# Delta-rule inverses as two stacked 64x64 blocks, with the freed memory as two more places for streamed weights

**Profile.** How to read it: one execution, slowest core, us unless ns; L and a number is a source line. 1 busy time by engine, 2 the same in 40 slices (tenths; PEclk the granted TensorE clock), 3 DMA queues, 4 the chain that set the end, 5 groups by cost and what they waited for, 6 DMA issues and landing times.

```text
span 1001.1 us, 13349 instructions; the slowest of 8 cores (994.9 to 1001.1 us)
## 1 busy us (share of the span) xinstructions
PE 844.0 (84%) x5446; PEld 455.1 (45%) x5446; DVE 391.8 (39%) x778; ACT 234.4 (23%) x364; POOL 27.2 (3%) x59
## 2 busy tenths in 40 slices
PE   5999999999999999999999998666667676666665
PEld 4688767765656666666644333111212231111111
DVE  5677676665766777676574400000000000000001
ACT  5633221211212553444144111111111100000011
POOL 3000000000000000000000000000000000000000
PEclk9999999999999999999999999999999999999999
DMA  8884387586666676667999999999999999999996
GB/s 248 249 274 125 92 238 240 149 241 182 183 211 179 196 242 184 195 169 234 306 318 346 323 333 339 334 343 338 335 336 346 338 333 343 340 338 336 343 342 235
DMA packets 65793, 269.71 MB, mean 269 GB/s; under 512 B 8754, under 2 KB 23106, under 8 KB 44228
## 3 DMA queue, kind: packets, MB, share of 16 engines
q1 hardware_dynamic: 64420, 264.65, 82.5%
q0 software_dynamic: 1312, 4.21, 1.1%
HBM read 264.10 MB, written 4.73 MB: 269 GB/s over the span
## 4 chain that ended last, share of the span: by engine, by line
PE 48%; DMA 44%; DVE 6%; issue 1%; ACT 1%; SPq 1%; DVEq 0%; ACTq 0%
PE ps L913 23%; DMA w_raw<-w_stream_in 22%; DMA w_more<-w_stream_in 14%; PE ps L945 12%; DMA w_late<-w_stream_in 6%; PE ps L963 5%; PE ps L968 4%; DMA ks<-kv_scratch 1%; PE ps L954 1%; DVE act L1921 1%; DVE rstd L1934 1%; PE ps L1122 1%; DVE y_t L1546 1%; DVE w_lo L1537 1%; PE ps L1126 1%
## 5 line engine op out<-in xcount | busy, mean ns | idle before, releaser
L913 PE MATMUL ps<-act,w_hi 128*128 128x512 f32 x768 | 254.7, 413 | 11.4 <-DVE act L1921 10.5
L913 PEld LDWEIGHTS ps<-act,w_hi 128*128 128x128 f32 x768 | 140.9, 191 | 50.1 <-issue 19.6
L913 PE MATMUL ps<-act,w_lo 128*128 128x512 f32 x384 | 152.8, 398 | 0.0
L1866 DVE TENSOR_TENSOR x<-x,ps 64x512 f32<-64x512 f32 x4 | 2.8, 690 | 380.4 <-ACT x L1411 380.4
L945 PE MATMUL ps<-w_more,gate 128*64 128x512 f32 x248 | 61.6, 605 | 29.3 <-DMA w_more<-w_stream_in 29.3
L945 PE MATMUL ps<-w_raw,own_f 128*64 128x512 f32 x352 | 85.0, 600 | 0.0
L913 PEld LDWEIGHTS ps<-act,w_lo 128*128 128x128 f32 x384 | 73.1, 190 | 17.2
L945 PE MATMUL ps<-w_more,u_f 128*64 128x512 f32 x216 | 52.2, 605 | 30.8 <-DMA w_more<-w_stream_in 30.8
L945 PE MATMUL ps<-w_raw,u_f 128*64 128x512 f32 x208 | 50.7, 604 | 27.8 <-DMA w_raw<-w_stream_in 27.8
L1537 DVE TENSOR_TENSOR w_lo<-w_raw,w_hi 128x1024 fp32r<-128x1024 f32 x45 | 55.0, 1223 | 38.2 <-ACT w_hi L1210 37.9
L945 PE MATMUL ps<-w_raw,gate 128*64 128x512 f32 x184 | 45.5, 604 | 20.4 <-DMA w_raw<-w_stream_in 20.4
(11 more groups left out here) (311 smaller groups left out, 980.2 us busy)
## 6 DMA issues: line engine op xcount, KB each, us to landing
w_more<-w_stream_in SPq DMA_DIRECT2D x74, 1024.0 KB, 9.3
w_raw<-w_stream_in SPq DMA_DIRECT2D x129, 512.0 KB, 7.4
w_raw<-w_stream_in SPq DMA_DIRECT2D x64, 1024.0 KB, 9.1
w_late<-w_stream_in SPq DMA_DIRECT2D x18, 1024.0 KB, 9.1
w_early<-w_stream_in SPq DMA_DIRECT2D x18, 512.0 KB, 6.6
w_early<-w_stream_in SPq DMA_DIRECT2D x9, 1024.0 KB, 9.3
kv_scratch<-s_t POOLq DMA_DIRECT2D x16, 256.0 KB, 6.5
x_raw<-x_t_in SPq DMA_DIRECT2D x3, 1024.0 KB, 14.8
```

The source lines that it names most:

```text
L913: mm = nc.tensor.matmul(ps[:, bank, :], wt[:, SPLIT_INDEX[n] % SPLIT, w], a[:, k, :], start=first and kk == 0 and i == 0, stop=last and kk ...
```

**Timings so far.**

- median of 3 runs: 1006.75 us (1003.82 to 1007.56)
- the profiled execution: 1002.86 us, span of its slowest core 1001.1 us
- busy in the span: TensorE 844.0 us (84%), weight loads 455.1 us, VectorE 391.8 us, ScalarE 234.4 us
- DMA: 269.71 MB, 269 GB/s over the span; the slices from 525 us on show 306 to 346 GB/s, but for the last
- chain that ended last: TensorE 48%, DMA 44%, VectorE 6%
- granted TensorE clock: 0.997

**Task.**

```
h = rms_norm(x, attn_norm)
q|k|v, z, a, b, xb, yb, gates = split(h @ w_in)
o_gdn = gated_deltanet(conv+silu(q,k,v), z, a, b)   # 8 heads of 128; chunked delta rule
o_lru = rglru(conv(xb), yb)                          # linear recurrence over the tokens
merged = sigmoid(gate_gdn) * (o_gdn @ w_branch_gdn) + sigmoid(gate_lru) * (o_lru @ w_branch_lru)
x = x + merged @ w_out
x = x + relu(rms_norm(x, mlp_norm) @ w_up)^2 @ w_down
out = rms_norm(x, final_norm)

# one chunk of the delta rule, per head (L is strictly lower triangular):
#   v_new = (I + L)^-1 (beta v - beta e^g k S);   S = e^g_last S + k_dec^T v_new
```

**Patch.** The matrices of the inverse (xts, xs, prod, and the masks pairs and level) held two 64x64 blocks on the diagonal of a 128x128 tile per head, with zeros elsewhere. Now the two blocks stand one above the other in a 128x64 tile. Each product on them is made of one 64x64 product per block, rows 0 to 63 and 64 to 127. The corner of L is kept as a 64x64 tile and the two products that carry it into the second block compute that block alone. The temporary `lam` moves to memory that is reused. w_raw has 16 places instead of 14. The gate tile g7 now lies wholly beside x2 and x3, g0 wholly and the first half of g1 beside x4 and x5, the rest of g1 beside x6 and x7; `UNITS_END` is 7.5 instead of 9.0.

```diff
-RAW, SPLIT, LOOK = 14, 2, 1
+RAW, SPLIT, LOOK = 16, 2, 1
...
     ("x0 x1", "g4 g5"),
-    ("x2 x3", "g6 g7-"),
-    ("x4 x5", "-g7 g0"),
-    ("x6 x7", "g1-"),
-    ("", "-g1 g2 g3 l0 l1 l2 l3"),
+    ("x2 x3", "g6 g7"),
+    ("x4 x5", "g0 g1-"),
+    ("x6 x7", "-g1"),
+    ("", "g2 g3 l0 l1 l2 l3"),
 ]
-UNITS_END = 9.0
+UNITS_END = 7.5
...
-                    xts_of = [sb(f"xts{k}", [P, GH, P], where=units) for k in range(2)]
-                    xs, k_s, e_g, g_bc = decay, vnew, lt, prod_b
+                    xts_of = [sb(f"xts{k}", [P, GH, BLOCK], where=units) for k in range(2)]
+                    prod = sb("prod", [P, GH, BLOCK], where=units)
+                    xs = decay[:, 0:GH // 2, :].rearrange("p h (b t) -> p (h b) t", t=BLOCK)
...
+            def diagonal_blocks(out4, lhs, rhs):
+
+                for h in range(GH):
+                    for b in range(P // BLOCK):
+                        rows = slice(b * BLOCK, (b + 1) * BLOCK)
+                        stationary = lhs[rows, h, rows] if lhs is lt else lhs[rows, h, :]
+                        mm = nc.tensor.matmul(out4[rows, h, :], stationary, rhs[rows, h], start=True, stop=True)
+                return mm
+
+            def last_block(lhs, rhs, row0):
+
+                for h in range(GH):
+                    mm = nc.tensor.matmul(bank4(B_R)[BLOCK:, h, :], lhs[row0:row0 + BLOCK, h, :], rhs[row0:row0 + BLOCK, h, :],
+                                          start=True, stop=True)
+                return mm
...
-                    narrow_heads(p_half(), lt, half_of(xs[:, :, :], n)).then_inc(p_done, 1)
+                    diagonal_blocks(p_half(), lt, half_of(xs[:, :, :], n)).then_inc(p_done, 1)
...
-                        narrow_heads(x_half(), xts, prod_e).then_inc(xx_done, 1)
+                        diagonal_blocks(x_half(), xts, prod_e).then_inc(xx_done, 1)
...
-                        narrow_heads(bank4(B_XT, P // 2), prod, half_of(xts[:, :, :], n, 1)).then_inc(xx_done, 1)
+                        diagonal_blocks(bank4(B_XT, BLOCK // 2), prod, half_of(xts[:, :, :], n, 1)).then_inc(xx_done, 1)
...
-                    heads(bank4(B_R), xts, rhs).then_inc(xr_done, 1)
+                    diagonal_blocks(bank4(B_R), xts, rhs).then_inc(xr_done, 1)
...
-                    heads(bank4(B_R), ltm_last, vnew).then_inc(lxr_done, 1)
+                    last_block(ltm_last, vnew, 0).then_inc(lxr_done, 1)
...
-                    heads(bank4(B_R), xts, prod_b).then_inc(vnew_done, 1)
+                    last_block(xts, prod_b, BLOCK).then_inc(vnew_done, 1)
...
-                    chain.then(tt(xts[:, :, :], lt[:, :, :], all_heads(pairs[:, :]), ALU.mult))
-                    chain.then(tt(xts[:, :, :], all_heads(ident[:, :]), xts[:, :, :], ALU.subtract))
+                    for b in range(P // BLOCK):
+                        rows = slice(b * BLOCK, (b + 1) * BLOCK)
+                        paired = tt(xts[rows, :, :], lt[rows, :, rows], all_heads(pairs[rows, :], BLOCK), ALU.mult)
+                    chain.then(paired)
+                    chain.then(tt(xts[:, :, :], all_heads(fold[:, :], BLOCK), xts[:, :, :], ALU.subtract))
```

More of the change, by code:

```diff
@@ L47 @@
 DB = D // COLS
+BLOCK = P // 2
 LEVELS = [1 << n for n in range(1, 6)]
@@ L426, in build_program @@
         fin_ss, fin_r = sb("fin_ss", [P, 3]), sb("fin_r", [P, 1])
-        lam = sb("lam", [P, 6, HEADS])
         gb_tok = sb("gb_tok", [P, 2, CHUNKS, 2 * HEADS])
@@ L442, in build_program @@
         token_mask = sb("token_mask", [P, T // TO])
-        causal, pairs, level = sb("causal", [P, P]), sb("pairs", [P, P]), sb("level", [P, len(LEVELS), P // 2])
+        causal, pairs, level = sb("causal", [P, P]), sb("pairs", [P, BLOCK]), sb("level", [P, len(LEVELS), BLOCK // 2])
         w_ga, w_gx = sb("w_ga", [P, 2, P]), sb("w_gx", [P, 2, P])
@@ L472, in build_program @@
                     ab_par = sb("ab_par", [P, 4, HEADS], where=early)
+                    lam = sb("lam", [P, 6, HEADS], where=early)
                 with ExitStack() as units:
-                    decay, lt, prod, prod_b, kd, rhs, vnew = [
-                        sb(n, [P, GH, P], where=units)
-                        for n in ("decay", "lt", "prod", "prod_b", "kd", "rhs", "vnew")]
-                    xts_of = [sb(f"xts{k}", [P, GH, P], where=units) for k in range(2)]
-                    xs, k_s, e_g, g_bc = decay, vnew, lt, prod_b
+                    decay, lt, prod_b, kd, rhs, vnew = [
+                        sb(n, [P, GH, P], where=units) for n in ("decay", "lt", "prod_b", "kd", "rhs", "vnew")]
+                    xts_of = [sb(f"xts{k}", [P, GH, BLOCK], where=units) for k in range(2)]
+                    prod = sb("prod", [P, GH, BLOCK], where=units)
+                    k_s, e_g, g_bc = vnew, lt, prod_b
+                    xs = decay[:, 0:GH // 2, :].rearrange("p h (b t) -> p (h b) t", t=BLOCK)
                     state = sb("state", [P, GH, P], where=units)
-                    prod_e = sb("prod_e", [P, GH, P // 2], where=units)
-                    ltm_last = sb("ltm_last", [P, GH, P], where=units)
+                    prod_e = sb("prod_e", [P, GH, BLOCK // 2], where=units)
+                    ltm_last = sb("ltm_last", [BLOCK, GH, BLOCK], where=units)
                     attn, qd = [sb(n, [P, GH, TO], where=units) for n in ("attn", "qd")]
@@ L495, in build_program @@
         x1_tok = x1[:, :, :].rearrange("p b t -> p (b t)")
+        level_b = zs[:, :, :].rearrange("p h t -> p (h t)")[:, 0:len(LEVELS) * BLOCK // 2].rearrange("p (n c) -> p n c", n=len(LEVELS))
         ps = ctx.enter_context(nc.psum_tensor("ps", [P, 8, T], F32))
@@ L533, in build_program @@
         kk_done, vt_done, kt_done, ks_done = sem("kk_done"), sem("vt_done"), sem("kt_done"), sem("ks_done")
-        lt_ready, last_cleared, last_ready, xs_ready = sem("lt_ready"), sem("last_cleared"), sem("last_ready"), sem("xs_ready")
+        lt_ready, last_ready, xs_ready = sem("lt_ready"), sem("last_ready"), sem("xs_ready")
         vt_used, kt_used, rhs_ready = sem("vt_used"), sem("kt_used"), sem("rhs_ready")
@@ L559, in per_head, with all_heads @@
             return column4.unsqueeze(2).to_broadcast([P, GH, n])
-        def all_heads(mask):
-            return mask.unsqueeze(1).to_broadcast([P, GH, P])
+        def all_heads(mask, n=P):
+            return mask.unsqueeze(1).to_broadcast([mask.shape[0], GH, n])
         def flat(tile3d):
@@ L570, in p_half @@
         def p_half():
-            return ps[:, B_PX, 0:GH * P // 2].rearrange("p (h t) -> p h t", h=GH)
+            return ps[:, B_PX, 0:GH * BLOCK // 2].rearrange("p (h t) -> p h t", h=GH)
         def x_half():
-            return ps[:, B_PX, GH * P // 2:GH * P].rearrange("p (h t) -> p h t", h=GH)
+            return ps[:, B_PX, GH * BLOCK // 2:GH * BLOCK].rearrange("p (h t) -> p h t", h=GH)
         def raw(n):
@@ L837, in _ @@
             later = pairs[:, :].rearrange("p (b h) -> p b h", h=2)[:, :, 1]
[L838 to L849, removed]
+            for block in range(2):
+                chain.then(nc.gpsimd.affine_select(out=later, in_=later, compare_op=ALU.not_equal, fill=1.0, base=-BLOCK * block,
+                                                   pattern=[[-2, BLOCK // 2]], channel_multiplier=1))
+            for block, masks in enumerate((level[:, :, :], level_b)):
+                chain.then(nc.gpsimd.memset(masks, 1.0))
+                for n, s in enumerate(LEVELS):
+                    rows = masks[:, n, :].rearrange("p (b r) -> p b r", r=s)
+                    chain.then(nc.gpsimd.affine_select(
+                        out=rows, in_=rows, compare_op=ALU.is_ge, fill=0.0, base=-s - BLOCK * block,
+                        pattern=[[-2 * s, BLOCK // (2 * s)], [0, s]], channel_multiplier=1))
+                    chain.then(nc.gpsimd.affine_select(
+                        out=rows, in_=rows, compare_op=ALU.is_ge, fill=0.0, base=2 * s - 1 + BLOCK * block,
+                        pattern=[[2 * s, BLOCK // (2 * s)], [0, s]], channel_multiplier=-1))
+            chain.then(nc.gpsimd.tensor_tensor(level[:, :, :], level[:, :, :], level_b, ALU.add))
             nc.gpsimd.affine_select(out=causal[:, :], in_=causal[:, :], compare_op=ALU.is_ge, fill=0.0,
@@ L1341, in invert @@
                     act.wait_ge(lt_ready, u + 1)
-                    if u == 0:
-                        act.wait_ge(last_cleared, 1)
-                    else:
+                    if u:
                         act.wait_ge(lxr_done, u)
-                    run(ltm_last[0:P // 2, :, P // 2:], lt[0:P // 2, :, P // 2:], ACT.Copy).then_inc(last_ready, 1)
+                    run(ltm_last[:, :, :], lt[0:BLOCK, :, BLOCK:], ACT.Copy).then_inc(last_ready, 1)
             def apply(u, s):
@@ L1357, in apply @@
                         act.wait_ge(coef_done, u + 2)
-                    run(prod_b[:, :, :], bank4(B_R), ACT.Copy).then_inc(lxr_copied, 1)
```

(11 more changed lines are left out.)

**Outcome.** About level: a run takes 0.42% less time than it did.

The changed kernel takes 1002.24 us (median), the kernel before, in the same comparison, 1005.58 us: ratio 0.9958, 95% interval 0.9945 to 0.9971, which is about 4.2 us faster. (Two of the eight executions of the changed kernel took over 1,074 us, with one die at a lower clock; the ratio leaves them out, the median doesn't.) 988 us had been forecast, with 974 us as the lowest and 1,000 us as the highest.

What follows compares the result with a forecast made beforehand. TensorE bounds the kernel until the weight places open, then full DMA. Terms of 13 us (units), 3.2 us (two places) and 2.5 us net (half gate tile) sum to about 19 us: 988 us, range 974 to 1,000 us.

Steps and rivals of the forecast that it cites:

- The frame: Until about 500 us TensorE sets the pace; the end is the weight places' opening plus remaining bytes at full DMA rate.
- the share of the units: Units run from about 130 to 570 us; some 84% of their 15 us saving lies before the opening: 13 us.
- The bytes: Ahead of the weight places' opening: 1.05 MB more by two places, 2.1 MB more by half a gate tile.
- The step that failed: In the units, smaller products save TensorE 15 us: about 8 in level products, about 7 in three others; 13 before opening.
- the three products of `apply`: Products with rhs, corner block and prod_b, about 8.7 us each: smaller stationaries should save about 7 us.
- The two terms of the stream: Bytes moved ahead of the opening: two more places 3.2 us, half a gate tile net 2.5 us.
- Two more places: Two more weight places put 1.05 MB ahead of the opening: 3.2 us at 332 GB/s.
- The half gate tile: 2.1 MB moves ahead of the opening: 6.3 us of transfers gained against 3.8 us of TensorE, net 2.5 us.
- The rival: 64-row products don't run side by side; 80 level steps go from 0.69 to about 0.9 us: 1,015 us; slower given 0.05.
- the VectorE work: VectorE's smaller operations are off the path; no gain counted for them.

**Why the prediction was wrong.**

**The frame held.** It said that the end is the moment when the x tiles' memory opens as further weight places, plus the bytes still to come at the full DMA rate, and that what TensorE saves before counts. With three of four heads left out of most level products the opening, counted from the core's first product with w_lo, came about 17.5 us earlier and the kernel took 984.3 us, 15 us less than with the change. The missing 2.5 us are hardly more than the two ratios' intervals together (some 2.2 us), so whether TensorE's time counts "in full" or a little less stays open. The opening came at 471 us and not near 500 us, but with 66 of the 80 level steps ahead of it (83%) the share of the units put there, 84%, was right. The bytes were right as well: at the opening (a core's first transfer into w_more) 94.0 MB had landed in the kernel before and 97.2 MB in the one after.

**The step that failed: what the block form saves TensorE.** The forecast was 15 us saved in the units, 8 in the level products (the short products of the inverse's five levels) and 7 in the three products of `apply`, 13 of them before the opening. Measured was no saving: the two large groups of level products are busy for 26.7 and 21.0 us after and for 26.7 and 21.3 us before, and the block form alone, with order and places as before, made the kernel 2.1 us slower (ratio 1.0021, 1.0012 to 1.0030) with its opening about 5 us later. This is the main cause of the small gain. Those 5 us are in the trace, start to start from the first product with w_lo to the opening: the level steps took 1.3 us more, the three products of `apply` 2.1 us, the own tiles between them 1.2 us, the other small products 0.5 us. Why only 2.1 us of the 5 reach the end stays open; the bytes ahead were the same (94.0 to 94.3 MB), and the stretch behind the opening was 1 us shorter on one core and 7 us on another. The prediction had seen that the weight loads nearly fill a level step (0.55 us of loads) and let them bind, but then still took 8 us off for the columns. It had also taken 0.69 us, from the first start to the last end, as the price of a step; start to start it was 0.565 us on average, and with the block form it is 0.585 us. What sets such a step is loading the stationary's columns, 64 before and 64 after, for two products side by side on different parts of the array: 16 records of the two blocks in turn took 0.58 us, and so did 8 records of one block alone. In a version of the changed kernel with other forms of the level products, cutting the stationary to 32 columns brought a group of 128 records from 5.2 to 3.5 us and its weight loads from 4.4 to 2.6 us; with the moving columns cut from 32 to 16 (5.5 us) or the rows raised from 64 to 128 (5.1 us) it stayed. The Trainium skill states on its page "TensorE: Matmul & The Clock Gate", section "LDWEIGHTS (loading the stationary operand)", that the time of a load goes with the columns, not with the contraction rows. The trace agrees, for rows (5.1 us with 128 of them, 5.2 us with 64) and for columns (the loads' 4.4 and 2.6 us).

**The same step, in the three products of `apply`.** They were to save 7 us by smaller operands and cost more instead: one of them held TensorE for 0.90 us on average before (0.81 us ahead of most wide tiles, up to 1.09 us ahead of own ones) and for 1.02 us after. The product with rhs became 16 records on two quadrants (a quadrant here is a 64x64 part of the array) for 8 on the whole array. The other two kept 8 records of 128 moving columns, and all of them now lie on one quadrant with nothing beside them. There the moving columns set the time: with 64 of them 32 records were busy for 2.7 us instead of 4.3 us, with half of the stationary's columns for 4.2 us. So here a quadrant cost no less than the whole array as long as the number of moving columns stayed.

**The two terms of the stream held.** Two more places were put at 3.2 us: with them taken back the kernel lost 3.7 us (ratio 0.9995 for 0.9958). The half gate tile ahead of the opening was put at 2.5 us net (6.3 us of transfers against 3.8 us of TensorE): with the old order, and the old end of the units, the kernel lost 3.2 us (ratio 0.9990), and with 14 places the new order gained 2.6 us. What the order and the units' end give each was not separated. Put together one by one, the parts are 2.1 us lost by the block form, 2.6 gained by the order and 3.7 by the places, or, the other way round, 3.1 by the places and 3.2 by the order. Both make 4.2 us, as they must; each part is good to some 1.6 us. The change's worth is the memory that the blocks set free and the bytes moved forward with it, not the arithmetic that they leave out.

**The rival had the units' sign right, but not the reason or the size.** It said that products of 64 rows don't run side by side, that a level step grows to 0.9 us, and that the kernel takes 1,015 us. The units did cost more, by 5 us ahead of the opening and not by 14. But the products do run side by side when the two blocks alternate (0.58 us); put block after block the same 16 records take 0.84 us. So 0.9 us is about what the form would have cost in the other order of its two loops.

**What the VectorE work was worth.** Its busy time fell from 391.8 to 369.6 us and, as forecast, no gain from it can be seen: the block form alone had VectorE at 370.2 us and was 2.1 us slower.

**To carry over.**

Before counting on a smaller matmul, ask which of its sizes is paid: for short products (32 moving columns) with a fresh stationary each time it was the stationary's columns, for products of 128 moving columns that stand alone on one quadrant the moving columns, and in no form tried the rows. If a small product is split over quadrants, alternate them in program order. Price a step from start to start, over many steps with different neighbours. And when a later stage runs at the full DMA rate, count a change in bytes that are ahead when that stage begins: 1 MB is 3 us here.

**What was not expected of the hardware.**

After a short idle time TensorE's clock fell and stayed mixed for long. The kernel after, core 0, 5 us stretches and two later ones (length in us, busy time of PE, PEld, DVE, ACT and POOL, granted clock, DMA share, GB/s):

```profile
530.00:535.00 5.00, 5.00 (x52) 2.65 (x52) 0.47 (x2) 4.67 (x7) 0.00 (x0) 1.00 1.02 357
535.00:540.00 5.00, 1.64 (x8) 0.29 (x4) 4.83 (x8) 2.29 (x3) 0.00 (x0) 0.99 0.96 329
540.00:545.00 5.00, 4.39 (x24) 1.78 (x26) 1.41 (x4) 0.32 (x1) 0.00 (x0) 0.50 0.98 352
...
600.00:650.00 50.00, 50.00 (x306) 19.97 (x304) 4.13 (x10) 8.20 (x17) 0.00 (x0) 0.86 1.00 338
650.00:700.00 50.00, 43.35 (x234) 13.37 (x230) 0.00 (x0) 7.44 (x15) 0.00 (x0) 0.86 1.00 342
```

TensorE had waited 4.0 us for VectorE's yg, which the l tiles multiply (the kernel before shows no such wait from 470 us on):

```profile
PE ps L952 <- DVE yg L1731: 4.0, 1, 4.0
```

With only g2 and g3 left between the last x tile and l0, the recurrent branch was, it seems, no longer done in time. Then the granted clock was 0.50, the lower level of 1.2 GHz, for 5 us, and 0.86 on average from 600 to 700 us. That TensorE fell behind by it shows in the chain of waits, which names TensorE up to 647 us and DMA transfers only from there (before: from 571 us):

```profile
641.41 6.24 PE ps L952 x14
647.66 8.86 DMA w_raw<-w_stream_in
```

No cost of it shows at the end: the DMA share stayed at 1.00 from 600 to 700 us, presumably since the 38 places took up the delay, and the version with 14 places in w_raw, whose profiled core had a clock of 1.00 in both of the later stretches, was slower by 3.7 us, where its two places fewer make 3.1 us. A chain that names an engine for 76 us more isn't yet time lost; the share of the DMA beside it tells. The wait alone does not decide what follows: with 14 places TensorE was busy for only 1.2 us between 535 and 540 us too, and the clock was 0.76 in the 5 us behind it, and in the version with other forms of the products (busy for 1.1 us) it was 0.50 and then 0.62; both were at 1.00 from 600 us on. What kept it at 0.86 in the changed kernel stays open.
